# Query weight of the expert lookup loaded by k tile: eight transfers over 128 partitions in place of four over 32

### Which function is being tuned?

```python
def reference(x, c, positions, ada_w, ada_b, ...):
    mod = silu(c) @ ada_w + ada_b                    # six parts of 2048 columns
    shift1, scale1, gate1, shift2, scale2, gate2 = jnp.split(mod, 6, axis=-1)
    h = modulate(rms_norm(x, pre_mix_g), shift1, scale1)
    proj = h @ w_in                                  # pooling mixer and latent attention
    ...
    y = jnp.concatenate([y_pool, y_mla], axis=-1) @ w_out
    x = x + gate1 * rms_norm(y, post_mix_g)
    h = modulate(rms_norm(x, pre_ffn_g), shift2, scale2)
    return x + gate2 * rms_norm(peer_ffn(h, ...), post_ffn_g)

def peer_ffn(h, w_q, sub_keys, expert_u, expert_v):
    q = (h @ w_q).reshape(t, 8, 2, 128)              # w_q is peer_wq
    sc = einsum('thpd,hpnd->thpn', q, sub_keys)      # then two rounds of top 16
    ...                                              # products with all rows of expert_u and expert_v,
                                                     # weighted by the gates of the experts picked
```

### What was edited?

A piece of `peer_wq` is loaded by k tile: eight transfers, each of 128 partitions by 512 columns (256 KB), in place of four, each of 32 partitions by 8 k tiles by 512 columns (512 KB). The bytes, the place of each row and the length of a contiguous run (2 KB) stay as they are. The ring's semaphore rises by 128 per such piece in place of 64; whoever uses a piece still waits for the whole of it.

```diff
     for n, key in enumerate(plan):
-        per_slot[n % SLOTS] += 64 if key[0] == "wq" else 16
+        per_slot[n % SLOTS] += 128 if key[0] == "wq" else 16
         where[key] = (n % SLOTS, per_slot[n % SLOTS])
...
-        wq_v = peer_wq[0].rearrange("(q k l) n -> q l k n", q=4, l=QUAD)
+        wq_v = peer_wq[0].rearrange("(q k l) n -> k q l n", q=4, l=QUAD)
...
                 elif kind == "wq":
-                    for q in range(4):
-                        sp.dma_start(wide(kind, i, 8 * h)[q * QUAD:(q + 1) * QUAD],
-                                     wq_v[q, :, ks, i * W:(i + 1) * W]).then_inc(done, 16)
+                    for k in range(8):
+                        sp.dma_start(wide(kind, i, 8 * h)[:, k, :],
+                                     wq_v[8 * h + k, :, :, i * W:(i + 1) * W]).then_inc(done, 16)
```

### Where does the old version spend its time?

How to read it: one execution, slowest core, us unless ns; L and a number is a source line. 1 busy time by engine, 2 the same in 40 slices (tenths; PEclk the granted TensorE clock), 3 DMA queues, 4 the chain that set the end, 5 groups by cost and what they waited for, 6 DMA issues and landing times.

```text
span 2152.3 us, 37807 instructions
## 1 busy us (share of the span) xinstructions
PE 1946.9 (90%) x12388; PEld 1757.5 (82%) x12388; DVE 1520.1 (71%) x2136; ACT 898.1 (42%) x1311; POOL 432.6 (20%) x290
## 2 busy tenths in 40 slices
PE   0489989798999999999999997679999999999995
PEld 0479658698999999999999997568888888888884
DVE  6897489775689999999976667975555555555554
ACT  1143233453334444444444445654444444444443
POOL 1000020000234444444444446840000000000001
PEclk9799859899999999999999999999999999999998
DMA  9989469979567676666677771045555555555553
GB/s 392 414 306 353 157 246 367 295 227 268 131 168 183 180 184 182 180 182 176 175 186 180 184 183 59 0 134 192 192 194 195 194 190 192 194 195 192 190 193 117
DMA packets 227889, 436.99 MB, mean 203 GB/s; under 512 B 23106, under 2 KB 157696, under 8 KB 214016
## 3 DMA queue, kind: packets, MB, share of 16 engines
q1 hardware_dynamic: 226240, 427.84, 63.9%
q0 software_dynamic: 1536, 8.48, 1.0%
q10 hardware_dynamic: 64, 0.02, 0.0%
HBM read 432.04 MB, written 4.21 MB: 203 GB/s over the span
## 4 chain that ended last, share of the span: by engine, by line
PE 79%; DVE 10%; DMA 3%; issue 3%; ACT 2%; DVEq 1%; SPq 1%; POOL 0%; ACTq 0%; POOLq 0%
PE ps L591 14%; PE ps L592 14%; PE ps L593 14%; PE ps L877 11%; PE ps L878 11%; PE ps L880 11%; DVE acc L1229 3%; DVE hotB L1636 2%; DMA ring<-in_ada_w_dram 2%; PE ps L586 2%; DMA i<-consts_dram 1%; DVEq L1636 1%; DVE ring_low L1237 1%; PE ps L568 1%; PE ps L703 1%
## 5 line engine op out<-in xcount | busy, mean ns | idle before, releaser
L591 PE MATMUL ps<-h2H,eH 128*128 128x256 f32 x2048 | 581.5, 284 | 5.8 <-DVE eL L1584 4.5
L592 PE MATMUL ps<-h2L,eH 128*128 128x256 f32 x2048 | 581.0, 284 | 0.0
L593 PE MATMUL ps<-h2H,eL 128*128 128x256 f32 x2048 | 580.9, 284 | 0.0
L1667 DVE TENSOR_TENSOR eL<-raw,eH 128x1024 fp32r<-128x1024 f32 x256 | 313.6, 1225 | 338.2 <-ACT eH L1175 338.2
L1175 ACT CAST eH<-raw 128x1024 fp32r<-128x1024 f32 x256 | 269.9, 1055 | 385.4 <-PE ps L880 379.8
L496 POOL TENSOR_TENSOR eL<-raw,eH 128x1024 fp32r<-128x1024 f32 x128 | 311.4, 2433 | 572.9 <-ACT eH L1101 572.9
L877 PE MATMUL ps<-eH,aH 128*128 128x512 f32 x1024 | 399.2, 390 | 3.6 <-DVE eL L1667 3.6
L591 PEld LDWEIGHTS ps<-h2H,eH 128*128 128x128 f32 x2048 | 394.6, 193 | 6.7 <-DVE eL L1584 5.2
L878 PE MATMUL ps<-eL,aH 128*128 128x512 f32 x1024 | 398.9, 390 | 0.0
L593 PEld LDWEIGHTS ps<-h2H,eL 128*128 128x128 f32 x2048 | 394.7, 193 | 0.0
L592 PEld LDWEIGHTS ps<-h2L,eH 128*128 128x128 f32 x2048 | 394.6, 193 | 0.0
(11 more groups left out here) (254 smaller groups left out, 2313.1 us busy)
## 6 DMA issues: line engine op xcount, KB each, us to landing
raw<-in_peer_u_dram SPq DMA_DIRECT2D x1024, 128.0 KB, 3.0
raw<-in_peer_v_dram SPq DMA_DIRECT2D x256, 512.0 KB, 3.4
ring<-in_ada_w_dram SPq DMA_DIRECT2D x48, 2048.0 KB, 19.9
ring<-in_w_out_dram SPq DMA_DIRECT2D x8, 2048.0 KB, 11.9
ring<-in_peer_wq_dram SPq DMA_DIRECT2D x32, 512.0 KB, 15.5
ring<-in_w_in_dram SPq DMA_DIRECT2D x6, 2048.0 KB, 14.7
ring<-in_w_uq_dram SPq DMA_DIRECT2D x2, 1536.0 KB, 9.0
ring<-in_w_in_dram SPq DMA_DIRECT2D x2, 1280.0 KB, 11.7
```

The lines of the kernel that those rows point to most:

```text
L591: pe.matmul(o, lh, rh, start=start, stop=False, skip_group_check=True)
L592: pe.matmul(o, lh, rl, start=False, stop=False, skip_group_check=True)
L593: return pe.matmul(o, ll, rh, start=False, stop=stop, skip_group_check=True)
L1667: dve.tensor_tensor(eL[:, slot, :], raw[:, slot, :], eH[:, slot, :].bitcast(F32), ALU.subtract).then_inc(v_lo, 1)
```

### How long did it take before?

| what | value |
|---|---|
| median of 3 runs | 2152.22 us (2151.8 to 2155.94) |
| profiled execution | 2155.08 us, its span 2152.3 us |
| busy share of TensorE, VectorE, ScalarE, GpSimd | 90%, 71%, 42%, 20% |
| bytes moved | 436.99 MB, mean 203 GB/s |
| `peer_wq` loads | 32 transfers of 512 KB, 15.5 us from issue to landing (median) |
| `ada_w` loads, `w_out` loads | 2048 KB each; 19.9 us and 11.9 us |
| query stage | products from 446.55 us on in steady order, last one at 550.53 us |

### What happened to the run time?

Slower: a run takes 4.1% more time than it did.

The kernel after takes 2240.71 us (median, 2239.86 to 2245.26) against 2152.01 us before: a ratio of 1.0414, 95% interval 1.0394 to 1.0433. It is 88.7 us slower. The profiled execution has a span of 2243.5 us.

What follows compares the result with a forecast made beforehand. The prediction took the query stage to be bound by its loads, with TensorE the bound after the change; 11 us of waits and about 3 us of clock gave 2152.2 - 14 = 2138 us, range 2131 to 2147 in 8 of 10 cases.

Steps and rivals of the forecast that it cites:

- The query stage is bound by its loads: Query stage: its chain of waits runs through two landings of ada_w pieces, 24.91 and 27.54 us, each queued behind peer_wq.
- A load into 32 partitions runs at half the rate of one into 128: Query-stage loads by 32 partitions: estimated at about 200 GB/s, against 403 GB/s in the w_out stage.
- The changed loads run at nearly the rate of the `w_out` stage: Query-stage loads over 128 partitions: a pair of pieces takes 10.4 us in place of 15.6.
- as the prediction had said of 330 GB/s: Query-stage loads: even 330 GB/s would nearly suffice, as three pairs are in the ring ahead.
- TensorE becomes the bound, and the stage ends near 537 us: Query stage: TensorE needs 11.3 us for a pair, loads 10.4; the end moves from 550.68 to near 537 us.
- The gain, 11 us of waits for low parts and 3 us of clock: TensorE in the query stage: 11 of 11.5 us of waits gained, about 3 more from no longer falling to low clock.
- the 14 forecast: Whole kernel: 14 us gained, from 2152.2 to 2138 us.
- The additional issues on SyncE are hidden: SyncE queue: four more issues per piece, about 0.45 us each, are hidden.
- The way to the slower side that was named, smaller transfers that cost more each: peer_wq loads: rate falls to some 150 GB/s, five pairs at 3.5 us more each, about 2170 us; slower 0.07.

### Why was the prediction wrong?

**The main cause.** The new transfers were served by four of the 16 DMA engines. Their target has 128 partitions, but their source is four groups of 32 rows (one per quarter of the matrix), and the load was shared out over four engines. With nothing changed but the number of groups in which the source holds the 128 rows of a transfer, the time went from 2240.71 us with four groups to 2168.55 us with eight and 2142.83 us with 16, against about 2152 us before. (With eight and 16 groups every row is loaded once, but not to the place that the product needs.) Completion packets, taken as one per engine that serves a transfer, were 4, 8 and 16 per transfer, and so was the number of 2 KB packets most often open at a time. The Trainium skill states this as a rule (DMA: Bandwidth & Descriptors, section "Why a DMA increments its semaphore by 16 and not by 1"): the number of engines is the largest one up to 16 that divides the slowest dimension (of a size above 1) of both sides. The three counts agree with it.

**How it became time.** A piece of the query weight, eight of the new transfers, is 1024 packets of 2 KB. On four engines that is 256 each, and at the measured 0.084 us (median) they take 21.5 us. The piece of `ada_w` queued behind it adds 16 packets of 8 KB to each engine, 0.458 us each here, 7.3 us. The sum, 28.8 us per pair of pieces, is an estimate (31.6 us with mean times in place of medians); the SyncE queue issued a pair every 28 us. TensorE needs 11.3 us for a pair (96 products at 19.30 us per 164). So the stage ran at the pace of four engines: TensorE's idle time ahead of the query products grew from 13.6 to 90.3 us, and the stage ended at 639.15 us in place of 550.68.

Of these 88.5 us, 76.7 are that idle time. Another 5.2 us are a later start: the first query product came at 442.40 us in place of 437.24, after ScalarE had waited 4.9 us for the first piece of the query weight, ahead of work on the norm that it had to do next. The 6.6 us left are in keeping with the clock: TensorE is granted 0.67 to 0.84 in the windows of 20 us between 480 and 540 us, where it had 0.83 to 1.00 before, a stretch at its lower level (1.2 GHz) mixed with one at the higher (2.4 GHz). No run took the clock apart from the waits.

**Step by step.**

- The query stage is bound by its loads: right. Its chain of waits ran through their landings before (24.91 and 27.54 us); slower loads moved its end by 88.5 us and the kernel's time by 88.7.
- A load into 32 partitions runs at half the rate of one into 128: right against the `w_out` stage, from which it was taken, but not fully for the new form. A 2 KB packet took 0.164 us into 32 partitions and 0.086 us in the `w_out` stage. In the changed kernel it took 0.084 us on four engines; in the run with 16 groups, where 16 engines worked, 0.119 us. The Trainium skill (SBUF — State Buffer, section "Door 1: The DMA port swizzle") states that 32 partitions reach eight of the 16 ports on SBUF's side. The ratio to the `w_out` stage, 1.9, agrees; that to the run with 16 groups is 1.4.
- The changed loads run at nearly the rate of the `w_out` stage: this step failed. It took the rate from the partitions and the length of a run alone, and took for granted that 16 engines serve a transfer as they serve `w_out`. Packets did get twice as fast, but only a quarter as many were open: a transfer of 256 KB every 2.46 us, about 107 GB/s, in place of the 403 GB/s that the `w_out` stage moves in all. Even with 16 engines the rate was missed in part: 304 and 330 GB/s in two windows with the DMA share at 1.04. That nearly sufficed, as the prediction had said of 330 GB/s.
- TensorE becomes the bound, and the stage ends near 537 us: wrong for the kernel as changed, and right where the loads kept 16 engines. With 16 groups the stage ended at 536.28 us in the profile, with TensorE at 164 records per 20 us.
- The gain, 11 us of waits for low parts and 3 us of clock: absent in the kernel as changed. With 16 groups the waits fell from 11.5 to 3.4 us, 8.1 of the 11, and the granted clock was 1.00 in both windows from 480 to 520 us (1.00 and 0.83 before). The gain in time was 8.4 us by the medians, that is 0.43% (0.22 to 0.65), and 13.3 us between the two profiled executions, of the 14 forecast.
- The additional issues on SyncE are hidden: right as such, with 0.60 us (median) each in the run with 16 groups, which issues as many. In the changed kernel they took 2.46 us each (the shortest 0.53), and the chain of waits from 420 to 660 us puts 61% of its time on them; as the same number cost so little with 16 groups, that is where the wait shows, not what made it.
- The way to the slower side that was named, smaller transfers that cost more each: the direction came true and the reason did not. With eight transfers of 256 KB per piece, still into 32 partitions, the kernel took 2151.59 us against 2151.27.

**What stays open.** With eight engines on all 128 partitions I had expected about 2150 us, near the kernel before, and measured 2168.55 us: packets of both kinds took longer than I had put in, on average 0.111 us for 2 KB (put in: 0.084) and 0.433 us for 8 KB (0.314). What slows them was not tried, and neither was why a 2 KB packet takes 0.119 us with 16 groups against 0.086 in the `w_out` stage. The runs varied the grouping on the source's side alone; that the target's side counts in the same way no run shows.

### What carries over to other kernels?

Before reshaping a load, look at the outermost dimension of both sides, not at the partitions alone: a view that puts a short dimension in front on the DRAM side (here four quarters) can leave most DMA engines idle for it. The sign in this profile was a stage that waits for loads while the DMA share is far below 1 (0.37 and 0.55 here), with long issues on the queue; count completion packets per transfer, or packets open at a time, to see how many engines work. When the issuing queue shows up on the chain, suspect first that what it feeds is pushing back, and settle it by a run with the same number of issues.

### What did the runs show of the hardware that was not expected?

- The pieces of `ada_w` suffered too. Their own form was unchanged, but their 8 KB packets took 0.458 us (median) beside transfers on four engines and 0.396 us beside eight, against 0.318 us beside 16. For 33.6 us of the changed kernel's 440 to 610 us 12 of them were open at a time, and not 16. The records do not name engines; 12 is the number that four engines busy with `peer_wq` would leave free. With eight groups it was 8, for 47.2 of 120 us.
- Half the engines on all partitions was worse than all engines on a quarter of the partitions: 2168.55 us against 2151.27 us, though 2 KB packets took 0.089 us (median; 0.111 on average) in the one and 0.164 us (0.156) in the other.
